# Operands of one-pass products at multiples of 128 bytes, and token jobs with 512 columns per product

## What was changed

`ahead` and all tensors that hold split operands are placed at multiples of 128 bytes, with a filler where needed. Three stages (the GLA values and output gates, the SSD gate z, the values of the dilated attention) replace two tokens jobs of 256 columns by two jobs with 512 columns and half of the weight rows each. The first begins the sum in a bank, the second adds to it, and only then is the bank read out, 512 columns at once. Waits for read-outs are counted accordingly, and jobs can name their banks.

```diff
+LINE = 128
+
+def aligned(mem, nc, name, shape, dtype):
+    short = -((nc.sbuf_base + 31) // 32 * 32) % LINE
+    if short:
+        mem.enter_context(nc.sbuf_tensor(f"short_{nc.next_id()}", [P, short // 4], F32))
+    return mem.enter_context(nc.sbuf_tensor(name, shape, dtype))
...
 class Pair:
-        self.hi, self.lo = (mem.enter_context(nc.sbuf_tensor(f"{name}_{part}", shape, F32R)) for part in ("hi", "lo"))
+        self.hi, self.lo = (aligned(mem, nc, f"{name}_{part}", shape, F32R) for part in ("hi", "lo"))
...
 class Cut:
-        sb = lambda part, dims: mem.enter_context(nc.sbuf_tensor(f"cut_{nc.next_id()}_{part}", dims, F32R))
+        sb = lambda part, dims: aligned(mem, nc, f"cut_{nc.next_id()}_{part}", dims, F32R)
...
+def tokens_jobs(nc, w, x, kt, at, evacuate, bank=None):
+    half = kt // 2
+    wide = lambda slot: slot.rearrange("p (k b) c -> p k (b c)", b=2)
+
+    def multiply(second):
+        first = half if second else 0
+
+        def run(bank, weights, t, low_ready):
+            return product_high_first(nc, bank, lambda part, k: part_of(x, part)[:, first + k, t * P:(t + 1) * P],
+                                      lambda part, k: wide(weights(part))[:, k, :], half, False, low_ready, begins=not second, ends=second)
+        return run
+
+    load = lambda first: lambda sp, raw, i, sem: load_wide(sp, w, raw, first, at, sem)
+    return [Job(TT, load(0), multiply(False), None, bank=bank), Job(TT, load(half), multiply(True), lambda bank, t, i: evacuate(bank, t), bank=bank)]
+
+def load_wide(sp, w, raw, first, at, sem):
+    sp.dma_start(raw.rearrange("p (k b) c -> p k (b c)", b=2), w[:, first:first + KD // 2, at:at + 2 * CW]).then_inc(sem, 16)
...
 def project(...):
+    reads = [job.tiles if job.evacuate else 0 for job in jobs]
+    read_credit = reads[-1] + 1
...
+    def bank_of(c, m):
+        if jobs[c].bank is not None:
+            return K.bank[jobs[c].bank + m]
+        return K.bank[(c if jobs[c].tiles < TT else c // 2) % 2 * TT + m]
+    def banks_read(c, i):
+        return i * sum(reads) + read_credit + sum(reads[:c]) - reads[c - 1]
...
-                    pe.wait_ge(read_out, settled(c, i))
+                    pe.wait_ge(read_out, banks_read(c, i))
...
 def gla(...):
-        project(nc, K, KD, [
-            tokens_job(nc, K.hT, KD, columns(w, lambda i, c=c: C_GLA_V + c * CW),
-                       lambda bank, t, i, c=c: nc.scalar.activation(vog[:, t, c * CW:(c + 1) * CW], bank, ACT.Copy if c < 4 else ACT.Silu))
-            for c in range(8)], beside=AcrossChunks(...), round_next=False)
+        jobs = []
+        for c in range(4):
+            jobs += tokens_jobs(nc, w, K.hT, KD, C_GLA_V + 2 * c * CW, lambda bank, t, c=c: nc.scalar.activation(
+                vog[:, t, 2 * c * CW:2 * (c + 1) * CW], bank, ACT.Copy if c < 2 else ACT.Silu))
+        project(nc, K, KD, jobs, beside=AcrossChunks(...), round_next=False)
...
 def program(nc, A, out):
-    K.ahead = nc.alloc_sbuf_tensor_at("ahead", [P, 2 * KD * P], F32R, offset=nc.sbuf_top - 8 * KD * P)
+    K.ahead_at = (nc.sbuf_top - 8 * KD * P) // LINE * LINE
+    K.ahead = nc.alloc_sbuf_tensor_at("ahead", [P, 2 * KD * P], F32R, offset=K.ahead_at)
```

More of the change, by code:

```diff
@@ L112, in opening_columns, with opening_wide @@
     return dict(loads=[lambda sp, sem, s=s, at=at: sp.dma_start(K.raw_columns[:, s], w[:, :, at:at + CW]).then_inc(sem, 16) for s, at in enumerate(columns)])
+def opening_wide(K, w, at):
+    return dict(loads=[lambda sp, sem, s=s: load_wide(sp, w, K.raw_columns[:, s], s * (KD // 2), at, sem) for s in range(2)])
 def opening_rows(K, w):
@@ L130, in all_openings @@
     yield dict(opening_columns(K, w_in, C_GLA_Q, C_GLA_Q + CW), ahead=False)
-    yield opening_columns(K, w_in, C_GLA_V, C_GLA_V + CW)
+    yield opening_wide(K, w_in, C_GLA_V)
     for b in range(3):
@@ L137, in all_openings @@
     yield opening_columns(K, w_ssd, SI, SI + CW)
-    yield opening_columns(K, w_ssd, 0, CW)
+    yield opening_wide(K, w_ssd, 0)
     yield dict(opening_rows(K, A.ssd_w_out_2[0]), ahead=False)
@@ L233, in product, with product_high_first @@
     return last
-def product_high_first(nc, out, a, b, kt, weights_first, low_ready):
+def product_high_first(nc, out, a, b, kt, weights_first, low_ready, begins=True, ends=True):
     split = (lambda pa, pb: pa) if weights_first else (lambda pa, pb: pb)
@@ L247, in product_high_first @@
             for n, (pa, pb) in enumerate(terms):
-                last = nc.tensor.matmul(out, a(pa, k), b(pb, k), start=(late == "hi" and k == 0 and n == 0),
-                                        stop=(late == "lo" and k == kt - 1 and n == len(terms) - 1))
+                last = nc.tensor.matmul(out, a(pa, k), b(pb, k), start=(begins and late == "hi" and k == 0 and n == 0),
+                                        stop=(ends and late == "lo" and k == kt - 1 and n == len(terms) - 1))
     return last
@@ L282, with __init__, channels_job @@
 class Job:
-    def __init__(self, tiles, load, multiply, evacuate, loads=1):
-        self.tiles, self.load, self.multiply, self.evacuate, self.loads = tiles, load, multiply, evacuate, loads
+    def __init__(self, tiles, load, multiply, evacuate, loads=1, bank=None):
+        self.tiles, self.load, self.multiply, self.evacuate, self.loads, self.bank = tiles, load, multiply, evacuate, loads, bank
 def columns(w, column):
     return lambda sp, raw, i, sem: sp.dma_start(raw, w[:, :, ds(column(i), CW)]).then_inc(sem, 16)
-def channels_job(nc, x, kt, load, evacuate, loads=1):
+def channels_job(nc, x, kt, load, evacuate, loads=1, bank=None):
@@ L301, in multiply @@
     def multiply(bank, weights, m, low_ready):
         return product_high_first(nc, bank[:, :], lambda part, k: weights(part)[:, k, m * P:(m + 1) * P], lambda part, k: part_of(x, part)[:, k, :], kt, True, low_ready)
-    return Job(CW // P, load, multiply, lambda bank, m, i: evacuate(bank[:, :], m, i), loads)
-def tokens_job(nc, x, kt, load, evacuate, rows=lambda t: slice(t * P, (t + 1) * P)):
+    return Job(CW // P, load, multiply, lambda bank, m, i: evacuate(bank[:, :], m, i), loads, bank)
@@ L310, in multiply, with tokens_job @@
+def load_wide(sp, w, raw, first, at, sem):
+    sp.dma_start(raw.rearrange("p (k b) c -> p k (b c)", b=2), w[:, first:first + KD // 2, at:at + 2 * CW]).then_inc(sem, 16)
+def tokens_job(nc, x, kt, load, evacuate, rows=lambda t: slice(t * P, (t + 1) * P), bank=None):
     def multiply(bank, weights, t, low_ready):
         return product_high_first(nc, bank[:, 0:CW], lambda part, k: part_of(x, part)[:, k, rows(t)], lambda part, k: weights(part)[:, k, :], kt, False, low_ready)
-    return Job(TT, load, multiply, lambda bank, t, i: evacuate(bank[:, 0:CW], t, i))
+    return Job(TT, load, multiply, lambda bank, t, i: evacuate(bank[:, 0:CW], t, i), bank=bank)
@@ L370, in sweep, with has_read @@
                 run(c, job, i)
+    def bank_of(c, m):
+        if jobs[c].bank is not None:
+            return K.bank[jobs[c].bank + m]
+        return K.bank[(c if jobs[c].tiles < TT else c // 2) % 2 * TT + m]
     def settled(c, i):
         return i * total + (credit + sum(tiles[:c]) - tiles[c - 1])
+    def has_read(c, m):
+        return read_credit + sum(reads[:c]) + m + 1
+    def banks_read(c, i):
+        return i * sum(reads) + read_credit + sum(reads[:c]) - reads[c - 1]
     now, then = next_opening(nc, K)
@@ L381, in project @@
                 block, (w_rounded, w_split, products, read_out, *beside.sems)):
-            beside.read = lambda eng, c, m: eng.wait_ge(read_out, credit + sum(tiles[:c]) + m + 1)
+            beside.read = lambda eng, c, m: eng.wait_ge(read_out, has_read(c, m))
             @block.sync
@@ L436, in run @@
                         low_ready = lambda: pe.wait_ge(w_split, i * n + c + 3) if m == 0 else None
-                        job.multiply(K.bank[c % 2 * TT + m], lambda part: part_of(cut, part)[c % 2], m, low_ready).then_inc(products, 1)
-                    beside.tensor(pe, c, lambda c, m: pe.wait_ge(read_out, credit + sum(tiles[:c]) + m + 1))
+                        job.multiply(bank_of(c, m), lambda part: part_of(cut, part)[c % 2], m, low_ready).then_inc(products, 1)
+                    beside.tensor(pe, c, lambda c, m: pe.wait_ge(read_out, has_read(c, m)))
                 pe.sem_inc(products, credit)
@@ L446, in run @@
                     beside.scalar_before(act, c)
-                    for m in range(job.tiles):
+                    for m in range(reads[c]):
                         act.wait_ge(products, i * total + (credit + sum(tiles[:c]) + m + 1))
-                        job.evacuate(K.bank[c % 2 * TT + m], m, i).then_inc(read_out, 1)
+                        job.evacuate(bank_of(c, m), m, i).then_inc(read_out, 1)
                     beside.scalar_after(act, c)
-                act.sem_inc(read_out, credit)
+                act.sem_inc(read_out, read_credit)
                 sweep(act, run)
@@ L722, in __init__ @@
         words = KD * (EG + NE)
```

(26 more changed lines are left out.)

## What the kernel has to compute

```python
# first block
proj = rms_norm(x, norm_g[0]) @ w_in
(lru_x, lru_g, nsa_q, nsa_kv, nsa_gate, gla_q, gla_k, gla_v, gla_og, gla_lr, merge_logit) = jnp.split(proj, cuts, axis=-1)
y_c = gla_mixer(gla_q, gla_k, gla_v, gla_og, ...)      # gla_v, gla_og: 1024 columns each
...
# second block, layer 0
zxbcdt = x @ w_in
z = zxbcdt[..., :SSD_D_INNER]                          # 2048 columns
xbc = silu(_causal_depthwise_conv(zxbcdt[..., SSD_D_INNER:SSD_D_INNER + SSD_CONV_DIM], conv_w, conv_b))
...
# second block, layer 1
qkv = (x @ w_qkv).reshape(bsz, s, 3, 3, 8, 64)         # three groups of q, k, v, 512 columns each
```

## Where the time went without the edit

| what | value |
|---|---|
| time, median of 3 runs | 3404.72 us (3396.61 to 3409.61) |
| profiled execution: span | 3389.3 us |
| TensorE busy (products) | 3007.8 us, 89% of the span |
| TensorE weight loads (overlap the products) | 2130.9 us, 63% |
| VectorE / ScalarE / GpSimd busy | 1155.7 / 851.3 / 468.5 us |
| bytes moved | 604.73 MB, mean 178 GB/s |

### Profiler output for the unedited kernel

How to read it: one execution, slowest core, us unless ns; L and a number is a source line. 1 busy time by engine, 2 the same in 40 slices (tenths; PEclk the granted TensorE clock), 3 DMA queues, 4 the chain that set the end, 5 groups by cost and what they waited for, 6 DMA issues and landing times. The chain is left out here.

```text
span 3389.3 us, 41253 instructions
## 1 busy us (share of the span) xinstructions
PE 3007.8 (89%) x15935; PEld 2130.9 (63%) x15935; DVE 1155.7 (34%) x1831; ACT 851.3 (25%) x1731; POOL 468.5 (14%) x662
## 2 busy tenths in 40 slices
PE   7998989899989999999899897888689898887875
PEld 6787769778768878789777533333278775333332
DVE  3553754323453333427364400000263463000002
ACT  2514841332223320114460111111111241111111
POOL 0031520000000000000260111111122321111111
PEclk9998999999989999999799898898789998989897
DMA  3242022134333323222004599999733126999996
GB/s 127 87 105 76 2 75 79 36 87 99 93 91 89 99 81 99 87 87 75 3 19 164 233 391 399 387 408 397 302 111 103 41 96 266 399 396 391 394 406 259
DMA packets 250299, 604.73 MB, mean 178 GB/s; under 512 B 39646, under 2 KB 203868, under 8 KB 225468
## 3 DMA queue, kind: packets, MB, share of 16 engines
q1 hardware_dynamic: 238268, 583.05, 47.4%
q0 software_dynamic: 10560, 16.27, 1.4%
q10 hardware_dynamic: 1344, 3.67, 0.5%
HBM read 595.56 MB, written 24.16 MB: 183 GB/s over the span
## 5 line engine op out<-in xcount | busy, mean ns | idle before, releaser
L2872 PE MATMUL bank<-slot,moe_xT 128*64 128x512 f32 x1856 | 492.7, 691 | 145.2 <-DMA slot<-in_moe_w_up 139.5
L2872 PEld LDWEIGHTS bank<-slot,moe_xT 128*64 128x64 f32 x1856 | 167.9, 159 | 428.5 <-issue 419.4
L2966 DVE TENSOR_TENSOR ex_h<-ex_gate,bank 64x512 f32<-64x512 f32 x64 | 44.2, 690 | 929.7 <-ACT ex_gate L2929 929.6
L248 PE MATMUL bank<-hT_hi,cut_lo 128*128 128x512 f32 x1248 | 312.9, 393 | 0.0
L248 PE MATMUL bank<-hT_hi,ahead 128*128 128x512 f32 x624 | 258.3, 414 | 28.7 <-DVEq L421 18.7
L248 PEld LDWEIGHTS bank<-hT_hi,cut_lo 128*128 128x128 f32 x1248 | 234.5, 188 | 53.2
L248 PE MATMUL bank<-hT_lo,ahead 128*128 128x512 f32 x624 | 256.2, 411 | 0.0
L248 PE MATMUL bank<-hT_hi,cut_hi 128*128 128x512 f32 x624 | 244.9, 392 | 1.1 <-DVE cut_hi L277 1.1
L248 PE MATMUL bank<-hT_lo,cut_hi 128*128 128x512 f32 x624 | 244.6, 392 | 0.0
L2889 PE MATMUL bank<-slot,ex_hT 128*64 128x512 f32 x960 | 217.4, 592 | 2.3 <-ACT ex_hT L2933 2.3
L2929 ACT ACTIVATE ex_gate<-bank 64x512 f32<-64x512 f32 x64 | 37.7, 590 | 621.7 <-PE bank L2872 621.6
(11 more groups left out here) (576 smaller groups left out, 5388.6 us busy)
## 6 DMA issues: line engine op xcount, KB each, us to landing
slot<-in_moe_w_gate SPq DMA_DIRECT2D x60, 2048.0 KB, 14.3
slot<-in_moe_w_up SPq DMA_DIRECT2D x60, 2048.0 KB, 18.8
slot<-in_moe_w_down SPq DMA_DIRECT2D x60, 2048.0 KB, 10.1
raw<-in_w_in SPq DMA_DIRECT2D x26, 1024.0 KB, 5.4
raw<-in_w_ffn_in SPq DMA_DIRECT2D x44, 512.0 KB, 5.0
raw<-in_ssd_w_in SPq DMA_DIRECT2D x20, 1024.0 KB, 5.3
raw<-in_attn_w_qkv SPq DMA_DIRECT2D x18, 1024.0 KB, 5.0
raw<-in_w_in SPq DMA_DIRECT2D x24, 512.0 KB, 4.3
```

The source lines that it names most:

```text
L248: last = nc.tensor.matmul(out, a(pa, k), b(pb, k), start=(late == "hi" and k == 0 and n == 0), stop=(late == "lo" and k == kt - 1 and n == ...
L2872: last = nc.tensor.matmul(GU[s][rows, :], xT[:, s, k * ER:(k + 1) * ER], raw[slot][which][:, k * HID:(k + 1) * HID], start=(k == 0), stop= ...
L2966: nc.vector.tensor_tensor(h[:, s, :], gate[:, s, :], GU[s][right, :], ALU.mult).then_inc(h_ready, 1)
```

## Expected

Outside the expert stages TensorE was taken as the bound, through the spacing of products. Terms of 12 + 6 + 5 + 10 = 33 us, taken as 28 us, gave 3376 us, range 3345 to 3399 us.

## Timing with the edit

Faster: a run takes 1.0% less time than it did.

The changed kernel takes 3365.92 us (median of 4 runs, 3357.3 to 3376.39), the kernel before 3400.66 us in the same runs; the ratio is 0.9895, with a 95% interval of 0.9868 to 0.9922. Timed once more, in four further runs, it takes 3375.68 us against 3402.72 us, a ratio of 0.9916 (0.989 to 0.9942). The gain is thus 27 to 35 us by the medians, 0.84 to 1.05% by the ratios.

A forecast was written before the change was run, and what follows sets the result against it.

The forecast's parts named there:

- Weights in `ahead`, 78 tiles at 0.15 us, 12 us: Projections: half of 156 tiles of 24 products use ahead; each falls from 5.59 to 5.44 us, 12 us in all.
- Misaligned `cut` tensors, 39 tiles at 0.16 us, 6 us: Projections: perhaps half of the tiles not using ahead are misaligned; aligning them saves 39 x 0.16 = 6 us.
- Output projections, 5 us: Output projections: about 1200 products of the same kind may give another 5 us.
- Token jobs, 88 tiles at 0.11 us, 10 us: Token tiles: 256 columns take 2.85 us, the same work in 512 columns 2.72 us; 88 of 96 change, 10 us.
- stages held by VectorE: A few stages, held by VectorE or by job switches, for which the 33 us sum was taken as 28 us.
- The slower way that was named: Token jobs: a pair's second job waits for the previous pair's late read-out; 22 jobs lose 2 us each, giving 3429 us.

## Looking back

### Why the prediction was right, and where its sum was not

The forecast was 3376 us, 28 us less than before, from a sum of 33 us: products that follow each other at a smaller spacing because of the alignment (23 us) and of the wider token products (10 us). Measured were 35 us less, and 27 us less when timed again. Two traces were taken of either kernel. In the first of each, the nine compared stages of projections are shorter by 15.1 us together and the stage of the gates and merges by 1.9 us (286.31 to 284.38); in the second the stages are shorter by 17.8 us and the gates and merges by 5.4 us (289.77 to 284.34, of which about 3.5 us is granted clock). So about half of the gain or more is where the forecast had it. The four terms of its sum, measured one by one below, come to some 20 us instead of 33; the rest of the 27 to 35 us is in stages that the sum did not have. That the total came so close is in part luck.

The main cause is the spacing of products, and what sets it is where the two operands of a product lie relative to each other. With weights in `ahead`, a tile of 24 products took 5.59 us and takes 5.44 us, 234 ns and 227 ns per product from `ahead`, with no idle time in either. With the alignment alone, and the token jobs as they were, the kernel took 3383.0 us instead of 3404.1 us. With every split operand at the same place within 256 bytes it took 3346.2 and 3342.8 us.

- **Weights in `ahead`, 78 tiles at 0.15 us, 12 us: right in size, in part by luck.** The means of the two groups of products fell from 414 to 406 ns and from 411 to 402 ns, 10.3 us in 1248 products, and the branch and `cut_lo` products gave another 2.8 us. But it was luck that the multiple of 128 at which `ahead` came to lie is 128 past a multiple of 256, as `hT` is. At a multiple of 256 its products would have gone from 234 to some 232 ns, as those of the moved `cut` tensors did (an estimate from these), and about a third of the gain would have come.
- **Misaligned `cut` tensors, 39 tiles at 0.16 us, 6 us: the step that failed.** I had taken 5.44 us for the price of an aligned operand. It is the price of two operands at the same place within 256 bytes. `cut` in the recurrence, the SSD and the dilated projections was moved to multiples of 128 that lie 128 bytes off the place of `hT`, and its products went from 233 or 234 to 232 ns only, where 227 were to be had; the groups from `cut_hi` gained 0.8 us in all. With every split operand at 128 past a multiple of 256 the same products take 227 ns and the kernel 3346.2 us; with all of them at multiples of 256, `hT` too, 227 ns and 3342.8 us.
- **Output projections, 5 us: half of it.** The one of the SSD went from 85.07 to 82.69 us: its `cut` came to lie at the place of its other operand, again by luck. The first block's merged output did not move (69.30 and 69.36 us), because its `cut` ended 128 bytes off, and the dilated attention's had the same place before. The feed-forward output went from 122.95 to 121.35 us, but not by its place: its `cut` went from 96 to 128 bytes off, and its products take what they took, as the lines below show (the three groups 199.1 us before, 199.2 us after). Its first eight products took 3.57 us and take 2.11 us; the mean granted clock of the stage was 0.99 and is 1.00 in both traces of the changed kernel. With the alignment alone the stage takes 122.77 us.
- **Token jobs, 88 tiles at 0.11 us, 10 us: mis-sized, about 5 us.** The GLA stage kept its promise and more: a pair of jobs went from 23.0 to 21.8 us, 4.3 us in the stage. The dilated attention's three pairs lie 128 bytes off; with the wide products alone its stage is 0.7 to 1.5 us shorter. The SSD gate gave nothing and became 1.5 us longer, 97.76 to 99.24 us. Of this some 0.4 us lies ahead of its last product, where a chain through ScalarE and VectorE sets the pace; the rest is behind that, where the next stage begins (mean granted clock 0.71 from there to the stage's end, 1.00 in the kernel before). I had allowed for stages held by VectorE by rounding 33 to 28 us, without seeing that this was one of them.

The feed-forward output's products by weights (those of the output projections have a line of their own, L232 and then L247), in the kernel before, in the changed kernel, and with every split operand at 128 past a multiple of 256 (count | busy us, mean ns | idle before):

```profile
L232 PE MATMUL bank<-cut_lo,ffn_hidden_hi 128*128 128x512 f32 x168 | 67.0, 399 | 0.0
L232 PE MATMUL bank<-cut_hi,ffn_hidden_hi 128*128 128x512 f32 x168 | 66.2, 394 | 0.0
```

```profile
L247 PE MATMUL bank<-cut_hi,ffn_hidden_hi 128*128 128x512 f32 x168 | 66.4, 395 | 0.0
L247 PE MATMUL bank<-cut_lo,ffn_hidden_hi 128*128 128x512 f32 x168 | 66.4, 395 | 0.0
```

```profile
L247 PE MATMUL bank<-cut_hi,ffn_hidden_hi 128*128 128x512 f32 x168 | 65.4, 389 | 0.0
L247 PE MATMUL bank<-cut_lo,ffn_hidden_hi 128*128 128x512 f32 x168 | 65.4, 389 | 0.0
```

The chain in the SSD gate, in the timeline of the changed kernel (start us, duration us, [idle before]):

```profile
1536.02 0.60 ACT L2280 ACTIVATE ssd_z<-bank 128x512 f32<-128x512 f32 x1 [2.19 <-PE bank L263]
1536.51 1.67 ACT L2254 ACTIVATE ssd_xbc<-conv_acc 128x512 f32<-128x512 f32 x3
1538.21 2.23 ACT L2230 ACTIVATE conv_acc<-ssd_xbc,vec 128x512 f32<-128x512 f32 x3
1540.48 6.05 DVE L2244 SCALAR_TENSOR_TENSOR conv_acc<-ssd_xbc,vec,conv_acc 128x512 f32<-128x512 f32 x9 [4.69 <-ACT conv_acc L2230]
...
1546.44 1.22 DVE L292 CAST cut_hi<-raw 128x2048 fp32r<-128x2048 f32 x1
...
1547.72 0.50 PE L263 MATMUL bank<-cut_hi,hT_hi 128*128 128x512 f32 x1 [0.71 <-DVE cut_hi L292]
```

ScalarE reads out the last bank of a pair, closes one group of the convolution and opens the next; VectorE works 6.05 us on that group, and only then rounds the next weights; TensorE has run dry and waits 0.71 us. From the read-out to the first product this is 11.7 us, longer than the products of the job between (11.2 us). The wait comes in three of the four pairs, and it takes back what faster products give: with all operands at the same place they are at 227 ns here too, the wait grows to 0.86 us, and the stage takes 97.55 us, as before the change.

- **The slower way that was named**, late read-outs that hold back the second job of a pair, did not come: the waits of 0.7 us in the SSD gate are for rounded weights, not for banks.
- **Clock.** The forecast had no term for it. The scan between the SSD projections takes 155 to 174 us, and the longer, the lower its mean granted clock (0.90 to 0.77); the unchanged kernel shows 164 and 174 us. Both traces of the changed kernel show 174 us, and both are of its longer runs: of its eight timed runs three took 3357 to 3365 us at a granted clock of 0.928 to 0.930 over the run, five 3374 to 3378 us at 0.921 to 0.925. Whether a change of operands moves this is not settled; the scan's own operands lie at the same addresses in both kernels. For the same reason the times of the halves do not add up: the wide token jobs alone were 21.5 us faster than before, and only some 4 us of that are in the stages that have them. The split of the measured gain between the two halves is therefore read from the stages (alignment 9 to 14 us, wide products 4 to 5 us), and what is beyond that stays open.

The Trainium skill ("SBUF — State Buffer", section "A bandwidth-pool intuition that's wrong (but worth ruling out)") gives TensorE a second, independent read port for weight loads beside the one for the moving operand. The traces here show that the time of a product does depend on the two operands together: at the same clock, 227, 232 or 234 ns per product go with their places relative to each other. Whether it is the two reads that meet, and where, no run shows.

### What to carry to other kernels

Where products follow each other without idle time and each has new weights, compare the spacing of groups that differ only in the tensor they read; 234 and 227 ns side by side in one stage was the whole find. Then look at the places of both operands of a product relative to each other, not at one operand's alignment: here the same place within 256 bytes was worth another 12 to 14 us in the projections, for one constant. Before widening a job, follow the chain that readies its weights; where that is longer than the products, nothing is gained. And before a stage's gain is put down to a change, look at its granted clock: the feed-forward output gained 1.6 us here with products that were no faster.

### What was not expected of the hardware

- The spacing of one-pass products with 512 columns depends on where stationary and moving operand lie relative to each other: 226.7 ns at the same place within 256 bytes, 232 to 233 ns when 128 apart, 233 to 234 ns on average when 32 or 96 apart. It holds with either operand as the stationary one (dilated token jobs, `hT` stationary: 227 ns with all at the same place, 232 to 233 ns on average with `cut` 128 off).
- Products of 256 columns don't follow this: 120 ns (2.88 us per 24) in the GLA stage with both operands at the same place, and 117 to 118 ns (2.80 us) in the SSD gate with `cut` at 160 past a multiple of 256. Aligning them alone made the latter slower, 2.86 us.
- The scan, whose operands the change leaves where they were, differs by 9.4 us between two traces of one kernel, with a mean granted clock of 0.81 and 0.77. A single trace against a single trace (3389.3 and 3371.9 us) shows half to two thirds of the measured gain.
